# VectorE's work in the feed-forward quads spread between PSUM additions, pass 4 moved back, and the convolution made over all tokens

## The diff under test

It replaces `added_after` by `steps_of(n)`, which gives for each item three short lists: VectorE's pieces before `c22`, before `c11` and before `c12`. The passes of this stage run in the order 1, 7 (of the item before), 5, 2, 6, 3, 4 (of the item before) in place of 1, 7, 5, 2, 4, 6, 3. The convolution runs over all 1024 tokens of a row at once (four operations a pair, no saved margin of the first half), reading two buffers of gate rows that alternate; its first tap, which ScalarE made, is made by VectorE (`tensor_scalar`). The two SiLUs stand at other places in ScalarE's list.

```diff
-    a_, c_, f_ = [two_rows(30), two_rows(32)], [two_rows(31), two_rows(33)], [two_rows(47), two_of(O0 + 6, 1)]
+    a_, c_, f_ = [two_of(30, 0), two_of(32, 0)], [two_of(30, 1), two_of(32, 1)], [two_rows(47), two_of(O0 + 6, 1)]
+    both_halves = lambda t: env.words(t, 0, 2 * T).rearrange("p (r t) -> p r t", r=2)
+    gate_rows, hid_rows = [both_halves(30), both_halves(32)], both_halves(46)
-    out_of = lambda q, m1: {1: a_[q > 0], 2: b_[q == 1], 6: c_[q > 0], 7: d_[q > 0], 5: e_[q > 0], 4: b_[0], 3: f_[q > 0]}[m1]
+    out_of = lambda q, m1: {1: a_[q % 2], 2: b_[q == 1], 6: c_[q % 2], 7: d_[q > 0], 5: e_[q > 0], 4: b_[0], 3: f_[q > 0]}[m1]
...
-        def added_after(n):
-
-            if not 4 <= n < LAST_N:
-                return []
-            q, m1 = items[n]
-            added = [(name, q) for name in {6: ("U2", "C11"), 7: ("U3",), 5: ("U4", "C22"), 4: ("C21",), 3: ("C12",)}.get(m1, ())]
-            if q == 1 and m1 in (3, 6, 7, 5):
-                added += {6: ends(0)[1:2], 7: ends(0)[2:4], 5: ends(0)[4:], 3: ends(1)[1:2]}[m1]
-            elif m1 in (3, 4):
-                added += {3: ends(q)[0:1] if q == 0 else ends(q)[1:2], 4: ends(q)[0:1] if q else []}[m1]
-            elif m1 in (1, 2):
-                added += {1: ends(q - 1)[2:4], 2: ends(q - 1)[4:]}[m1]
-            return added
+        conv_steps = lambda g: ([("conv", g, 1)], [("conv", g, 2)], [("conv", g, 3)])
+
+        def steps_of(n):
+
+            if n < 9:
+                return [], {5: [("U2", 0)], 6: [("C11", 0), ("U3", 0)], 7: [("U4", 0)], 8: [("C22", 0), ("C21", 0)]}.get(n, []), []
+            q, p = (1, (1, 2, 3, 4, 6)[n - 9]) if n < 14 else ((n - 14) // 7 + 2, (n - 14) % 7)
+            g = q - 1
+            if p == 0:
+                return [("C21", g)], [], []
+            if p == 1:
+                return [("C12", g)], [("tap", g, 0), ("tap", g, 1)], [("conv", g, 0)]
+            if p == 2:
+                return conv_steps(g)
+            if p == 3:
+                return [("U2", 1)] if q == 1 else [], [("mul", g, 0)], [("mul", g, 1)]
+            if q == 1:
+                return {4: ([("C11", 1), ("T3", 0)], [("T1", 0), ("U3", 1)], [("T2", 0)]), 6: ([("T4", 0)], [("U4", 1)], [("C22", 1)])}[p]
+            return {4: ([("U2", q), ("T3", g)], [("C11", q)], [("T1", g)]), 5: ([("U3", q)], [("T2", g)], [("T4", g)]),
+                    6: ([("U4", q)], [("C22", q)], [])}[p]
+
+        def silus_after(n):
+
+            g = 0 if n == 10 else (n - 16) // 7 + 1 if n >= 16 and (n - 16) % 7 == 0 else None
+            return g if n < LAST_N else None
...
             for n in range(LAST_N + 1):
...
+                if two_level(n):
                     quads.copy(act, n, "t1")
+                if silus_after(n - 1) is not None:
+                    silu(silus_after(n - 1), 1)
+                if two_level(n):
                     quads.copy(act, n, "t5")
-                for key in tapped(n)[0]:
-                    first_tap(*key)
-                if activated(n) is not None:
-                    silu(activated(n), 0)
+                    quads.copy(act, n, "t2")
                 if two_level(n - 1):
                     quads.copy(act, n - 1, "c21")
-                if two_level(n):
-                    quads.copy(act, n, "t2")
-                if activated(n) is not None:
-                    silu(activated(n), 1)
-                for key in tapped(n)[1]:
-                    first_tap(*key)
-            first_tap(10, 1)
+                if silus_after(n) is not None:
+                    silu(silus_after(n), 0)
             silu(10, 0)
             silu(10, 1)
...
-            def conv(g, h):
-                copy.wait(dve, "tap", g, h)
-                to, from_ = hid(h), (a_, c_)[h][g > 0]
-                taps = lambda j: [tap(j, 2 * g + r) for r in range(2)]
-                if h == 0:
-                    v_.tensor_copy(past, from_[:, :, HALF - 2:HALF])
-                base = step.n
-                for r in range(2):
-                    step.mark(v_.scalar_tensor_tensor(to[:, r, 1:], from_[:, r, 0:HALF - 1], taps(1)[r], to[:, r, 1:], ALU.mult, ALU.add))
-                for r in range(2):
-                    dve.wait_ge(tap_done, base + 1 + r)
-                    ins = v_.scalar_tensor_tensor(to[:, r, 2:], from_[:, r, 0:HALF - 2], taps(0)[r], to[:, r, 2:], ALU.mult, ALU.add)
-                if h:
-                    ...
-                hidden.mark(ins, "conv", g, h)
+            def first_tap(g, r):
+                if r == 0:
+                    hidden.wait(dve, "C12", g)
+                    if g:
+                        dve.wait_ge(*stored(g - 1))
+                    else:
+                        made_late.wait(dve, at_item[0, 3], "p1")
+                hidden.mark(v_.tensor_scalar(hid_rows[:, r, :], gate_rows[g % 2][:, r, :], tap(2, 2 * g + r), None, ALU.mult), "tap", g, r)
+
+            def conv(g, k):
+                r, back = k % 2, 1 + k // 2
+                if k > 1:
+                    hidden.wait(dve, "conv", g, k - 2)
+                else:
+                    hidden.wait(dve, "tap", g, r)
+                to, from_ = hid_rows[:, r, back:], gate_rows[g % 2][:, r, 0:T - back]
+                hidden.mark(v_.scalar_tensor_tensor(to, from_, tap(2 - back, 2 * g + r), to, ALU.mult, ALU.add), "conv", g, k)
...
             for n in range(LAST_N + 1):
+                first, second, third = steps_of(n)
+                for key in first:
+                    add_up(key)
                 if two_level(n - 1):
                     quads.add_block(dve, n - 1, "c22")
...
-                for key in added_after(n - 2)[1:]:
+                for key in second:
                     add_up(key)
                 if two_level(n):
                     quads.add_block(dve, n, "c11")
+                for key in third:
+                    add_up(key)
+                if n == LAST_N - 1:
+                    late.right_sums(dve, 0)
+                if two_level(n):
                     quads.add_block(dve, n, "c12")
-                for key in added_after(n - 1)[:1]:
-                    add_up(key)
...
-            conv(10, 1)
+            combine("C12", 10)
+            first_tap(10, 0)
+            first_tap(10, 1)
+            for k in range(4):
+                conv(10, k)
             late.right_sums(dve, 1)
-            for key in ends(10)[2:]:
-                add_up(key)
+            mul(10, 0)
+            mul(10, 1)
+            for o in ("T3", "T1", "T2", "T4"):
+                sum_of_hidden(o, 10)
...
 PASSES = ((1, 0), (7, -1), (5, 0), (2, 0), (4, -1), (6, 0), (3, 0))
+LATE_PASSES = ((1, 0), (7, -1), (5, 0), (2, 0), (6, 0), (3, 0), (4, -1))
```

More of the change, by code:

```diff
@@ L1752, in rest_of_first_block @@
     two_rows = lambda t: env.tile(t).rearrange("p (r t) -> p r t", r=2)
-    a_, c_, f_ = [two_rows(30), two_rows(32)], [two_rows(31), two_rows(33)], [two_rows(47), two_of(O0 + 6, 1)]
+    a_, c_, f_ = [two_of(30, 0), two_of(32, 0)], [two_of(30, 1), two_of(32, 1)], [two_rows(47), two_of(O0 + 6, 1)]
+    both_halves = lambda t: env.words(t, 0, 2 * T).rearrange("p (r t) -> p r t", r=2)
+    gate_rows, hid_rows = [both_halves(30), both_halves(32)], both_halves(46)
     d_, e_ = [two_of(O0, 1), two_rows(6)], [two_of(O0 + 2, 1), two_rows(7)]
     b_ = [two_of(O0 + 4, 1), two_of(O0 + 6, 1)]
-    out_of = lambda q, m1: {1: a_[q > 0], 2: b_[q == 1], 6: c_[q > 0], 7: d_[q > 0], 5: e_[q > 0], 4: b_[0], 3: f_[q > 0]}[m1]
+    out_of = lambda q, m1: {1: a_[q % 2], 2: b_[q == 1], 6: c_[q % 2], 7: d_[q > 0], 5: e_[q > 0], 4: b_[0], 3: f_[q > 0]}[m1]
     t_new = {"T3": half_of(env, O0, 0, 1), "T2": half_of(env, O0, 1, 1), "T4": half_of(env, O0, 2, 1)}
     hid = lambda h: two_of(46, h)
-    past = env.small_words[:, HALF:HALF + 4].rearrange("p (r t) -> p r t", r=2)
     flat = env.cfh.rearrange("p i t -> p (i t)")
@@ L1838, in before_out @@
                 dve.wait_ge(residual_out[0], residual_out[1] + 32)
-            key = {1: ("conv", q - 1, 0), 2: ("C21", q - 1), 6: ("conv", q - 1, 1), 7: ("mul", q - 1, 0), 5: ("mul", q - 1, 1), 4: ("C11", q),
+            key = {1: ("conv", q - 2, 3), 2: ("C21", q - 1), 6: ("conv", q - 2, 3), 7: ("mul", q - 1, 0), 5: ("mul", q - 1, 1), 4: ("C11", q),
                    3: ("C12", q - 1)}[m1]
@@ L1852, in rest_of_first_block @@
         pairs = lambda name: [("x", name, p) for p in range(2)]
-        ends = lambda q: [("conv", q, 0), ("conv", q, 1), ("mul", q, 0), ("mul", q, 1), ("T3", q), ("T1", q), ("T2", q), ("T4", q)]
-        def added_after(n):
-            if not 4 <= n < LAST_N:
-                return []
-            q, m1 = items[n]
-            added = [(name, q) for name in {6: ("U2", "C11"), 7: ("U3",), 5: ("U4", "C22"), 4: ("C21",), 3: ("C12",)}.get(m1, ())]
-            if q == 1 and m1 in (3, 6, 7, 5):
-                added += {6: ends(0)[1:2], 7: ends(0)[2:4], 5: ends(0)[4:], 3: ends(1)[1:2]}[m1]
-            elif m1 in (3, 4):
```

(79 more changed lines are left out.)

## What the kernel has to compute

```python
h = rms_norm(x, norm_ffn_g)
gate, up = h @ w_ffn_gate, h @ w_ffn_up      # each 1024 -> 2816 (22 tiles of 128)
gate = causal_depthwise_conv(gate, ffn_conv_w)   # 3 taps along the tokens, one weight per channel and tap
hidden = silu(gate) * up
x = x + hidden @ w_ffn_down                  # 2816 -> 1024
```

## Where the time went without the edit

| what | before |
|---|---|
| time, median of 3 | 3280.38 us |
| the profiled execution's own time | 3280.2 us |
| its span | 3278.4 us |
| TensorE busy | 3098.1 us (95%) |
| VectorE busy | 2024.9 us (62%) |
| GpSimd busy | 1293.7 us (39%) |
| ScalarE busy | 864.7 us (26%) |
| stage of the two-level quads of the change (line 3634) | about 822 to 1390 us |
| in it, of 50 us each from 1030 to 1380: TensorE busy | 43.0 to 43.4 us |
| the same: VectorE busy | 35.9 to 38.8 us |
| the same: GpSimd busy | 33.1 to 37.6 us |
| the same: ScalarE busy | 13.2 to 14.5 us |
| the same: granted TensorE clock | 0.93 to 0.97 |

### One profiled run, no edit

One profiled execution on the slowest core, in us unless ns is written; L12 is line 12 of the kernel. 1 busy time (PEld: TensorE's weight loads), 2 busy tenths in 40 slices (PEclk: granted clock), 3 DMA queues, 4 the chain that ended last, 5 costly groups with the idle time before them and its releaser, 6 DMA issues.

```text
span 3278.4 us, 35350 instructions
## 1 busy us (share of the span) xinstructions
PE 3098.1 (95%) x13146; PEld 2088.2 (64%) x13146; DVE 2024.9 (62%) x2806; ACT 864.7 (26%) x1552; POOL 1293.7 (39%) x1025
## 2 busy tenths in 40 slices
PE   8997998999888898899999999999999999999997
PEld 3455564864577776788844454544554588888886
DVE  2386887733777777777733846664113755577877
ACT  3343334321222322200022333413212344410002
POOL 0010110003676766645621000053013698865555
PEclk9998999999999999999999999999999999999998
DMA  4220111242222222275512211112112233367552
GB/s 138 66 64 27 52 37 45 91 142 77 77 97 71 74 71 74 94 254 215 180 51 75 69 52 52 52 52 79 63 52 90 97 129 139 119 225 256 213 192 96
DMA packets 206281, 335.74 MB, mean 102 GB/s; under 512 B 10144, under 2 KB 123296, under 8 KB 205344
## 3 DMA queue, kind: packets, MB, share of 16 engines
q1 hardware_dynamic: 206112, 333.47, 29.4%
HBM read 269.21 MB, written 64.23 MB: 102 GB/s over the span
## 4 chain that ended last, share of the span: by engine, by line
PE 78%; DVE 13%; issue 3%; POOL 2%; ACT 2%; DMA 1%; SPq 0%; DVEq 0%; POOLq 0%; ACTq 0%
PE psum L3634 17%; PE psum L3905 15%; PE psum L181 10%; PE psum L2690 8%; PE psum L407 7%; PE psum L2083 3%; PE psum L4472 3%; PE psum L3651 3%; DVE arena L2350 1%; PE psum L563 1%; DVE arena L1380 1%; DVE arena L1378 1%; DVE arena L2389 1%; DVE arena L2353 1%; DVE arena L3679 1%
## 5 line engine op out<-in xcount | busy, mean ns | idle before, releaser
L3634 PE MATMUL psum<-arena 128*128 128x256 f32 x2632 | 621.0, 390 | 81.7 <-DVE arena L3679 76.8
L3634 PEld LDWEIGHTS psum<-arena 128*128 128x128 f32 x2632 | 510.7, 195 | 171.4 <-DVE arena L3679 85.9
L3905 PE MATMUL psum<-arena 128*128 128x256 f32 x2660 | 582.4, 382 | 11.5 <-POOL arena L3931 6.4
L3905 PEld LDWEIGHTS psum<-arena 128*128 128x128 f32 x2660 | 508.2, 191 | 84.3 <-POOL arena L3931 7.6
L407 PE MATMUL psum<-arena 128*128 128x512 f32 x768 | 338.2, 599 | 7.2 <-DVE arena L1236 4.9
L181 PE MATMUL psum<-arena 128*128 128x512 f32 x768 | 332.4, 592 | 1.5 <-ACT arena L4642 1.5
L407 PEld LDWEIGHTS psum<-arena 128*128 128x128 f32 x768 | 146.3, 192 | 189.8 <-issue 185.0
L181 PEld LDWEIGHTS psum<-arena 128*128 128x128 f32 x768 | 145.8, 190 | 182.1 <-issue 180.6
L2690 PE MATMUL psum<-arena 128*128 128x512 f32 x576 | 250.9, 594 | 0.0
L2690 PEld LDWEIGHTS psum<-arena 128*128 128x128 f32 x576 | 108.8, 190 | 136.0 <-issue 136.0
L3634 PE MATMUL psum<-arena,consts_sb 128*128 128x256 f32 x632 | 157.9, 384 | 3.8 <-POOL consts_sb L3717 3.3
(11 more groups left out here) (543 smaller groups left out, 4854.9 us busy)
## 6 DMA issues: line engine op xcount, KB each, us to landing
arena<-w_in SPq DMA_DIRECT2D x42, 1024.0 KB, 5.3
arena<-mlp_w SPq DMA_DIRECT2D x72, 512.0 KB, 6.9
arena<-w_ffn_down SPq DMA_DIRECT2D x36, 512.0 KB, 7.0
arena<-mlp_w SPq DMA_DIRECT2D x8, 2048.0 KB, 9.1
mlp_hidden_T<-arena SPq DMA_DIRECT2D x32, 512.0 KB, 2.6
arena<-mlp_hidden_T SPq DMA_DIRECT2D x16, 1024.0 KB, 5.6
arena<-w_out SPq DMA_DIRECT2D x12, 1024.0 KB, 5.3
mlp_hidden_B<-arena SPq DMA_DIRECT2D x24, 512.0 KB, 2.6
```

The source lines that it names most:

```text
L3634: mm = self.env.nc.tensor.matmul(self.ps(n, m), left[:, k, :], right[:, k, :], start=(m in (1, 5, 2) and k == 0), stop=(k == 1), skip_grou ...
L3905: mm = self.env.nc.tensor.matmul(ps[:, 256 * r:256 * r + 256], left[:, s, r * P:(r + 1) * P], right[:, s, :], start=(first and s == 0 and ...
```

## A guess before measuring

The prediction took TensorE to set the pace in the feed-forward quads, with VectorE nearly full. Nine pairs save 69 us, mixed items 6 us, the tail gives 5 us back: 3210 us, 8 in 10 between 3188 and 3238 us.

## Timing with the edit

Faster: a run takes 2.2% less time than it did.

The changed kernel takes 3208.14 us (median of 4 runs, 3207.78 to 3211.79) against 3281.16 us before (4 runs): the ratio is 0.9781, 95% interval 0.9764 to 0.9798, or 73.0 us less. The profiled execution's span went from 3278.4 to 3206.0 us. Line 3634 of before is line 3614 of after, 3679 is 3659, 2389 is 2356, 3905 is 3885; the convolution's lines 2350 and 2353 are now 2327, and the tap on VectorE is 2318.

The account below looks back on a forecast made before the run.

Parts of the forecast that it names:

- The main cause: Feed-forward quads: TensorE waits 66.1 us for VectorE's PSUM additions behind long strings of work; cutting these removes the waits.
- The way of the wait: Feed-forward quads: strings of VectorE work stand between a product and the c22 addition that pass 4 needs.
- The pair: A pair of hidden tiles in the feed-forward quads falls from 52.4 to about 44.7 us, saving 7.7 us, times nine.
- Pass 4: Pass 4 after passes 6 and 3: c22's slack grows from two passes to four, 1.7 to 3.5 us.
- What is left in a pair: 1 to 3 us of waits a pair, from VectorE's nearly full load and a SiLU ahead of a copy for pass 3.
- VectorE's load: VectorE's work a pair falls from about 40 to 37 us; convolution with taps some 10 us, convolution before some 13.5 us.
- The mixed items: The mixed items before the run of feed-forward pairs save 6 us.
- The end: The tail gives some 5 us back: all of the last convolution comes before the last product's right sums.
- The sum: Whole kernel: 69 us from nine pairs, plus 6 us in the mixed items, with some 5 us given back: 3210 us.

## Review

### Why the prediction was right, and where its steps were not

The forecast was 3210 us (3188 to 3238); the kernel went from 3281.16 to 3208.14 us, 73.0 us less.

**The main cause, right.** Before the change TensorE stood still behind VectorE: its list held strings of outer sums and convolution between the additions of PSUM to the temporaries, and TensorE waited 66.1 us for such additions between 860 and 1330 us, with half clock after the longest. After the change no wait in the run of pairs is on VectorE, the clock is 1.00 in place of 0.93 to 0.97, and a pair takes 44.3 us in place of 52.4. That it is the place of the work, and not its amount or its engine, is shown for 34.5 of the 73.0 us: with the same six operations of tap and convolution gathered into one string of 8.7 us the kernel took 3242.69 us, 34.5 us more. The rest is read from the traces.

**The way of the wait, only half right.** The prediction had the strings delay the c22 addition that pass 4 needs. In the kernel before the wait does end there, but the same string also holds a SiLU on ScalarE for 6.69 us, and the copies behind it, which pass 6 needs, are done only 0.6 us before that addition. With the new order of passes put into the kernel before, TensorE waits as long as before, 5.14 us once a pair, now for such a copy. In the changed kernel with one string it waits 2.9 us, again for a copy.

**The pair, right in size.** 44.7 us a pair was forecast, 44.3 us measured. Eight pairs at 8.1 us give 65 us, where nine at 7.7 gave 69.

**Pass 4, wrong.** The prediction counted its later place, four passes of slack in place of two, among the causes. With the old order put back under the new spread the kernel took 3206.45 us, the same as with the new one: waits of 0.6 us a pair for the additions came back, and the waits for GpSimd shrank from 1.1 to 0.7 us. Put into the kernel before, with one copy of ScalarE moved ahead of another, the new order is worth 28 us (3251.94 us). It takes away the short waits for the additions, which the spread takes away as well, so the two gains do not add.

**What is left in a pair, wrong in its reason.** 1 to 3 us of waits were forecast, from VectorE's load of 37 us and from a SiLU ahead of a copy. The 1.7 us above TensorE's own 42.6 us are GpSimd's: it is busy 48.9 of 50 us and waits for nobody. With one of its sums cut from 3.32 to 1.30 us in each pair the kernel took 3190.11 us, and TensorE was busy 50.00 of 50 us with VectorE's list unchanged. GpSimd's 33 to 38 us of 50 stood in the profile before, on average 34.9 us, which is 36.5 us a pair; over 44.7 us that makes about 41 us of 50. The prediction never added them up. The measured load is higher still, 43.4 us a pair, because the operations themselves got longer: the sum that takes 3.32 us took 2.36 us before.

**VectorE's load, right within 2 us.** Taps and convolution cost 11.0 us a pair, where about 10 was forecast, from 13.5 us; the taps took 1.86 us each and not 1.2. Its whole load is about 39.4 of 50 us, 34.9 us a pair, where 37 was forecast. The tap's move brought nothing: with it on ScalarE again the kernel took 3204.55 us.

**The mixed items, too small.** 6 us were forecast. TensorE's waits between 822 and 935 us fell from 21.3 us (17.1 for VectorE, 3.0 for ScalarE, 1.2 for GpSimd) to 8.8 us, all for GpSimd: 12.5 us less.

**The end, right in size by luck, wrong in its way.** 5 us back were forecast because the last convolution comes ahead of the second item's right sums. That wait only went from 0.78 to 1.06 us. What grew is the wait before the last pass, from 1.49 to 7.64 us. The changed list makes the hidden sums of pair 9 later, so their stores to DRAM start 17.0 us before the last product (1301.79 to 1318.83 us) in place of 22.6 us (1368.15 to 1390.77 us); the first item's right sums need tiles that are read back behind those stores, VectorE stands 5.28 us for them, and the c22 addition that the last pass needs stands behind. That is read from the traces; the one experiment on it (sums after c12) left them ahead of c22 and changed nothing, so how much of the wait another order would save is not tested.

**The sum.** Pairs 65 us, mixed items 12.5 us, the end -6 us: 71.5 us, of 73.0 us measured. The forecast had 69, 6 and -5 us. That it came within 2 us of the measured time is partly luck: the pairs gave 4 us less and the mixed items 6.5 us more than was said.

**Open.** The kernel with one string is still 36.6 us faster than the kernel before beside it (3279.31 us). It keeps the new order of passes, the spread of the outer sums, the SiLUs' new places and VectorE's shorter convolution, and what each of these gives was not tried apart, but for the order of passes.

### What to carry to other kernels

Where an engine works through its list in order and another waits for short operations in it, look at how long the string ahead of each such operation is and compare it with the slack, pass by pass; the busy share (here 75% of VectorE) does not show it. Two cures for one wait don't add: try each alone. Before forecasting a shorter period, divide every engine's busy time per period by the new one: the engine nearest to full is a candidate for the next limit, even if nothing waited for it before. Here that gives 82% for GpSimd (36.5 of 44.7 us), and 98% was measured, because operations that overlap more also take longer; so leave a margin, and test the candidate by taking some of its work away.

### What the runs showed of the hardware

GpSimd's operations take longer beside some of VectorE's. Rows of GpSimd's sums of the changed kernel (the same operation on the same shape; at their shortest 0.72 us), with VectorE's outer sums of the same stretch:

```profile
1082.73 1.41 DVE L2356 TENSOR_TENSOR arena<-arena 128x1024 f32<-128x1024 f32 x1
1083.13 1.59 POOL L3702 TENSOR_TENSOR arena<-arena 128x256 f32<-128x256 f32 x1
...
1086.06 0.72 POOL L3700 TENSOR_TENSOR arena<-arena 128x256 f32<-128x256 f32 x1
1086.85 0.73 POOL L3702 TENSOR_TENSOR arena<-arena 128x256 f32<-128x256 f32 x1
1087.33 1.33 DVE L2356 TENSOR_TENSOR arena<-arena 128x1024 f32<-128x1024 f32 x1 [0.88 <-ACT arena L3651]
1087.54 1.72 POOL L3697 TENSOR_TENSOR consts_sb<-arena 128x256 f32<-128x256 f32 x1
```

The 0.72 us operations ran while VectorE waited or added from PSUM (1084.49 to 1087.33 us), the 1.59 and 1.72 us ones beside VectorE's outer sums, which have two operands in SBUF; both end 0.6 us after the outer sum does. A pair has 28 such sums and four of 2.35 us at their shortest, 29.6 us in all; GpSimd was busy for 48.9 of 50 us, 43.4 us a pair, so by this estimate 13.8 us of it are stretch. The Trainium skill (SBUF — State Buffer, "Who interferes with whom") says that a VectorE instruction with two SBUF inputs contends with a GpSimd instruction that reads SBUF and that the one that comes later blocks; the rows above agree with that. Elsewhere in the trace the same sums also take 1.05 to 1.2 us, and no run here tests the rule by itself.

VectorE's tap of 1024 columns took 0.71 us in the last pair, where GpSimd stood still (two in 1.42 us), and 1.86 us on average in the run of pairs. Still, taking both taps away from VectorE shortened a pair by 0.5 us only, with GpSimd as busy as before: less work on VectorE does not give its time to GpSimd one for one. What the rest of it went into was not followed further.
